# Where the key mask is added to the position bias: two GpSimd instructions or eight VectorE pieces

## The edit

The two GpSimd instructions and their waits go. VectorE does the addition in eight pieces of 65 x 4 x 192 elements, one for each head group g and block b. The pieces of group g stand behind the `feed` of query tile g and ahead of the sum of query tile g, for g = 0 to 3. VectorE now waits for the two DMAs and for the feed-forward's end, once, ahead of the query tiles; `soft_in(g)` waits for the pieces up to its own group.

```diff
+            def bias_masked(g):
+                hs = slice(GQ * g, GQ * g + GQ)
+                for b in range(2):
+                    v.tensor_tensor(biasm[0:QB, b, hs], bias[0:QB, hs],
+                                    kmask[0:QB, b:b + 1, :].to_broadcast([QB, GQ, KB]), ALU.add).then_inc(biasm_done, 1)
...
-                if g == 0:
-                    v.wait_ge(biasm_done, 2)
+                v.wait_ge(biasm_done, 2 * g + 2)
...
+            v.wait_ge(bias_in, 16)
+            v.wait_ge(kmask_in, 16)
+            v.wait_ge(w_done, N_KV)
             for i in range(KT):
                 feed(N_Q1 + i + 2)
+                if i < KVH:
+                    bias_masked(i)
                 halves_added(qT[:, i, :], i % 4, q1_out, HD ** -0.5)
...
-            gp.wait_ge(bias_in, 16)
-            gp.wait_ge(kmask_in, 16)
-            gp.wait_ge(w_done, N_KV)
-            for b in range(2):
-                gp.tensor_tensor(biasm[0:QB, b], bias[0:QB],
-                                 kmask[0:QB, b:b + 1, :].to_broadcast([QB, QH, KB]), ALU.add).then_inc(biasm_done, 1)
```

## The computation

```
s = einsum('bnqhgd,bnkhd->bnhgqk', q, k_band) * (SWA_HEAD_DIM ** -0.5)
s = s + bias[None, None]
s = where(mask[None, :, None, None], s, -inf)
m = maximum(max(s, axis=-1, keepdims=True), sink)
```

## Where the time went without the edit

| | |
|---|---|
| median of three runs | 1026.63 us |
| profiled execution | 1025.34 us |
| its span, core 2 (slowest) | 1023.6 us |
| spans of the 8 cores | 1013.1 to 1023.6 us |
| TensorE busy | 912.5 us, 89% |
| VectorE busy | 707.3 us, 69% |
| ScalarE busy | 442.2 us, 43% |
| GpSimd busy | 185.1 us, 18% |

### One profiled run, no edit

One profiled execution on the slowest core, in us unless ns is written; L12 is line 12 of the kernel. 1 busy time (PEld: TensorE's weight loads), 2 busy tenths in 40 slices (PEclk: granted clock), 3 DMA queues, 4 the chain that ended last, 5 costly groups with the idle time before them and its releaser, 6 DMA issues.

```text
span 1023.6 us, 16488 instructions; the slowest of 8 cores (1013.1 to 1023.6 us)
## 1 busy us (share of the span) xinstructions
PE 912.5 (89%) x6616; PEld 839.5 (82%) x6616; DVE 707.3 (69%) x1084; ACT 442.2 (43%) x797; POOL 185.1 (18%) x146
## 2 busy tenths in 40 slices
PE   2089789999999999998999999999888879999896
PEld 2078788888899999988879999999677447999896
DVE  2655465877568878877667677877577625899853
ACT  1044352222213233323446666444145534898763
POOL 0000000000000012111145544411230000255422
PEclk9579899999999999899989999999879559999999
DMA  8886763323277888769815555699315005478660
GB/s 236 240 264 161 196 188 114 103 102 103 80 254 258 278 280 293 239 212 276 276 62 186 186 185 183 203 324 338 128 40 187 20 1 165 157 263 265 231 231 29
DMA packets 58915, 192.88 MB, mean 188 GB/s; under 512 B 6101, under 2 KB 13655, under 8 KB 58583
## 3 DMA queue, kind: packets, MB, share of 16 engines
q1 hardware_dynamic: 48384, 176.18, 52.3%
q10 hardware_dynamic: 10455, 15.65, 5.8%
HBM read 188.08 MB, written 3.73 MB: 187 GB/s over the span
## 4 chain that ended last, share of the span: by engine, by line
PE 51%; DVE 21%; DMA 13%; issue 7%; ACT 5%; POOL 2%; ACTq 1%; DVEq 0%; POOLq 0%
DMA raw<-in_stream 13%; PE ps L422 12%; PE ps L423 12%; PE ps L424 12%; DVE w_split L1253 8%; DVE raw L1236 4%; PE ps L428 3%; PE ps L429 3%; ACT w_split L882 3%; PE ps L838 2%; PE ps L461 2%; PE ps L661 1%; PE ps L781 1%; DVE conv L1599 1%; POOL w_split L1709 1%
## 5 line engine op out<-in xcount | busy, mean ns | idle before, releaser
L1253 DVE TENSOR_TENSOR w_split<-raw,w_split 128x1024 fp32r<-128x1024 f32 x194 | 249.4, 1290 | 107.0 <-ACT w_split L882 106.1
L882 ACT ACTIVATE w_split<-raw 128x1024 fp32r<-128x1024 f32 x224 | 234.8, 1052 | 158.3 <-DMA raw<-in_stream 118.8
L422 PE MATMUL ps<-tokens,w_split 128*128 128x260 f32 (+1 forms) x448 | 147.9, 330 | 35.9 <-DVE w_split L1253 30.0
L1236 DVE SCALAR_TENSOR_TENSOR raw<-raw,c_row 128x1024 f32<-128x1024 f32 x112 | 150.0, 1349 | 35.0 <-DMA raw<-in_stream 34.7
L1709 POOL TENSOR_TENSOR w_split<-raw,w_split 128x1024 fp32r<-128x1024 f32 x30 | 72.5, 2415 | 421.8 <-ACT w_split L882 421.7
L423 PE MATMUL ps<-tokens,w_split 128*128 128x260 f32 (+1 forms) x448 | 144.5, 323 | 0.0
L424 PE MATMUL ps<-tokens,w_split 128*128 128x260 f32 (+1 forms) x448 | 144.2, 322 | 0.0
L422 PEld LDWEIGHTS ps<-tokens,w_split 128*128 128x128 f32 x448 | 88.0, 196 | 45.1 <-DVE w_split L1253 32.4
L422 PE MATMUL ps<-h_layer,w_split 128*128 128x260 f32 x384 | 110.6, 288 | 3.6 <-DVE h_layer L1556 1.8
L423 PE MATMUL ps<-h_layer,w_split 128*128 128x260 f32 x384 | 109.8, 286 | 0.0
L424 PE MATMUL ps<-h_layer,w_split 128*128 128x260 f32 x384 | 109.7, 286 | 0.0
(11 more groups left out here) (202 smaller groups left out, 2024.6 us busy)
## 6 DMA issues: line engine op xcount, KB each, us to landing
raw<-in_stream SPq DMA_DIRECT2D x328, 512.0 KB, 5.1
raw<-in_xt SPq DMA_DIRECT2D x8, 512.0 KB, 5.3
x_keys<-in_x ACTq DMA_DIRECT2D x2, 1528.0 KB, 10.3
gs_dram<-spare ACTq DMA_DIRECT2D x16, 130.0 KB, 3.7
silu_g<-gs_dram ACTq DMA_DIRECT2D x1, 2080.0 KB, 8.5
x_keys<-in_x ACTq DMA_DIRECT2D x1, 1040.0 KB, 15.2
qtab<-in_qtab ACTq DMA_DIRECT2D x1, 1040.0 KB, 9.9
bias_dram<-bias_row ACTq DMA_DIRECT2D x1, 1040.0 KB, 14.0
```

Source lines behind the costliest of these rows:

```text
L422: pe.matmul(o, wh, xh, start=first, stop=False)
L882: act.activation(w_r[:, m % NW, 0, :], landed(act, PLACE[m]), ACT.Copy).then_inc(w_hi, 1)
L1236: v.scalar_tensor_tensor(r, r, 1.0, c_row, ALU.mult, ALU.mult, accum_out=mods[:, u:u + 1]).then_inc(unit_used, 1)
L1253: v.tensor_tensor(w_r[:, m % NW, 1, :], landed(v, PLACE[m]), w_r[:, m % NW, 0, :].bitcast(F32), ALU.subtract).then_inc(raw_used, 1)
```

## On the chip

The kernel now needs 0.8% less time.

Over 20 runs of each kernel the median went from 1026.94 to 1018.16 us. The ratio of after to before is 0.992, with a 95% interval of 0.9899 to 0.9941: 6 to 10 us gained. The forecast was 1018.7 us, with a range from 1015.7 to 1022.0.

The account below looks back on a forecast made before the run. It took the chain of waits leaving TensorE, busy 89% of the 1023.6 us span, as the bound. Stalls removed -10.7, pieces +2.7, waits +0.1 gave -7.9 us: 1018.7 us from the median, range 1015.7 to 1022.0.

Parts of the forecast that it names:

- The stalls and what holds VectorE: Layer 0/1 boundary: two-SBUF-input VectorE operations wait for whole GpSimd instructions; removal saves VectorE 10.4 us.
- the stalls stay: Rival at the layer boundary: something other than the GpSimd addition holds VectorE; 1029.4 us, chance 0.03.
- Step 1: Layer boundary: L454 starts 4.45 us earlier; 2.0 us of the first stall lost again behind TensorE's clock-keeping products.
- Step 2: Layer boundary: without the idle time TensorE has full clock from about 739.5; L1541 starts 4.9 us earlier.
- Steps 2 and 3: Layer boundary: full clock brings L1541 4.9 us forward; the last h_layer follows at 746.9, 8.9 us earlier.
- Step 4: Key/value tiles behind the boundary: TensorE follows VectorE at full clock; gain there 10.7 us after 0.2 us allowed loss.
- The pieces: Query tiles 0 to 3: eight VectorE pieces of 0.88 us; six decide, costing 2.7 us at tile 5.
- Nothing downstream takes it back: After the query tiles: no DMA added or moved, no wait on a weight transfer; stages after 787 unchanged in length.
- The rivals: Clock low at boundary, 0.09; clock falls among query tiles, 0.09; pieces at 1.68 us each, 0.04; stalls remain, 0.03.

Follow-up runs that it names:

- experiments 3 to 5: Kernel before, GpSimd addition in eight instructions: ms_diag to soft_in(0) 46.8 us; changed kernel plus idle GpSimd addition: 44.7 us; changed kernel plus GpSimd memset: ms_diag 0.43 us.
- Experiment 6: Changed kernel without both groups of clock-keeping products around the second root of the layer 0/1 boundary: 8.26 us to last h_layer, 13.32 us on to nsink.
- experiment 2: Changed kernel with six pieces instead of eight, those of head group 3 left out: nsink to soft_in(0) 20.45 to 20.47 us.
- experiment 4: Changed kernel plus one idle GpSimd addition of two SBUF tensors (65 x 1920 elements) in the old place: ms_diag to soft_in(0) 44.7 us.

## Review

### Why the prediction was right

- **The stalls and what holds VectorE: right.** Both went (0.43 and 0.49 us); experiments 3 to 5 show the cause, and exclude that the stalls stay for another reason.
- **Step 1, the keeping products hide part of the gain: right, a little large.** L454 starts 1.8 us after ms_diag has ended on core 1 and 0.9 to 1.8 us on the others; 2.0 was forecast. Experiment 6 shows that these products can't simply go.
- **Step 2, the clock returns without the stall: right,** with 0.98 and 1.00 of full clock where the earlier trace rows have 0.50.
- **Steps 2 and 3, from ms_diag to the last h_layer: sized too long.** 9.8 us were forecast (736.64 to 746.4) from one core and one place of the clock step. Core 1 needed 9.74, the median core 9.05 and core 2 itself 8.83, where the clock fell only behind the one-column products: they took 2.05 us there instead of 3.15, and the keeping products 3.59 instead of 4.19. The term that was too long is the 739.1 us at which L454 was to start, 2.5 us behind the start of ms_diag: measured were 2.3 us on core 1 and 1.4 on core 2.
- **Step 4, boundary and key/value stage together: close, in part by luck.** 10.7 us forecast, 10.6 measured by the medians. But the forecast was worked out from core 2 of before, whose key/value stage was 1.1 us longer than the median (13.47 against 12.34). Against that core, 32.1 us, the median core after, 20.4 us, is 11.8 us shorter. The long start of L454 made the forecast gain smaller, and the choice of core made it larger. The idle time of VectorE ahead of the split, 0.5 us in the forecast, is 0.37.
- **The pieces: right.** 0.88 us forecast, 0.87 from start to start (1.74 a pair), 0.95 recorded. The cost, with waits, was put at 2.8 us and is 2.9. Six pieces decide, two are free: experiment 2. Query tile 5 is 2.8 us late against tile 1 (10.55 instead of 7.77 us); 2.7 was forecast. TensorE waits for the splits of tiles 4 and 5, as forecast (0.88 and 0.89 us), and also 0.31 us for that of tile 3.
- **Nothing downstream takes it back: right.** The attention takes 51.32 us in both kernels.
- **The rivals: none came true.** The granted clock was full in the key/value products (1.00) and stayed at 1.00 among the query tiles, with TensorE busy 12.1 of 14.2 us; a piece costs 1.13 ns an element, not 2.19; the stalls did not stay.
- **What was not forecast:** 1 us less after the attention. The prediction had allowed a microsecond or two for clock steps that fall elsewhere; that the change causes this one is not shown.

### What to carry to other kernels

That nobody waits for the result of a long GpSimd instruction with SBUF inputs does not take it off the critical path. Look which VectorE operations overlap it and how long they are for their shape; a row of many times its usual length is the sign (9 and 16 times here). If such work moves to VectorE, its price is not its duration but what exceeds VectorE's slack, counted up to the tile where the next engine's lead is used up; pieces placed in waits already there cost almost nothing in their stage (17.81 us against 17.58 without any at the query tiles). After a stall goes, look for what was hidden behind it: here the clock-keeping products. With them the boundary takes 0.8 us more (9.05 against 8.26) and the key/value stage 2.0 us less (11.30 against 13.32), so they are still worth it.

### What the runs showed of the hardware that had not been expected

- The two engines take turns, one instruction each, and each can hold up the other: eight GpSimd additions met by VectorE products took 15.35 us instead of 13.46 (1.99 to 2.01 us each behind a VectorE product, 1.80 otherwise), and a 4-element GpSimd root took 1.65 us instead of 1.00 behind a VectorE piece.
- In experiment 4 TensorE sat idle 2.19 us (core 5) between keeping products, with one-column products at half clock not long before. The granted clock was 1.00 in the idle time and for about 1 us behind it, and then fell to 0.50 (3.65 us for records of 2.10 us). On core 6, idle for 2.04 us, it stayed at 1.00. In the changed kernel, waits of 0.31, 0.88 and 0.89 us within 6.5 us left it at 1.00 too. What decides between these cases is not shown.
